# Expert layers: gate and up with tokens stationary and weights moving, the result turned on TensorE, prompts' down product and scatter per expert

### What is the reference?

```python
def expert_choice_ffn(x, w_router, w_gate, w_up, w_down):
    b, n, d = x.shape
    t = x.reshape(b * n, d)
    cap = CAPACITY_FACTOR * (b * n) // N_EXPERTS
    aff = jax.nn.softmax(jnp.einsum('td,de->te', t, w_router).astype(jnp.float32), axis=-1)
    g, idx = lax.top_k(aff.T, cap)
    xe = t[idx]
    hid = jax.nn.silu(jnp.einsum('ecd,edf->ecf', xe, w_gate)) * jnp.einsum('ecd,edf->ecf', xe, w_up)
    ye = jnp.einsum('ecf,efd->ecd', hid, w_down) * g[..., None].astype(x.dtype)
    out = jnp.zeros_like(t).at[idx.reshape(-1)].add(ye.reshape(-1, d))
    return out.reshape(b, n, d)
```

### What was edited?

- Gate and up have the 128 sample tokens of `h_t` stationary and the weights moving, 512 columns at a time, into one bank each (`products`). The 32 prompt tokens stand in each of the four 32-column parts of the array, and each part gets a quarter of gate and up, 256 columns (`prompts`).
- The hidden values come out with tokens on the partitions; they are turned by TensorE transposes (`turn_hidden`, `turn_hidden_prompt`) and copied from PSUM by ScalarE.
- The prompts' down product runs per expert, a quarter of the output columns in each part of the array, and its rows are scattered per expert as quarter rows, 128 of them, to places `4 * token + quarter`. `add_up_rows` and what belongs to it are gone.
- Down weights use two buffers.

```diff
-        pe.transpose(self.tp[1][0:CAP_P, 0:NE], self.at_pf[lo:hi, :], per.ident[lo:hi, lo:hi])
+        for i in range(4):
+            pe.matmul(self.banks[0][i * CAP_P:(i + 1) * CAP_P, 0:4], self.at_pf[lo:hi, :], per.ident[lo:hi, lo + i:hi:4],
+                      start=True, stop=True, skip_group_check=True)
         for m, src in enumerate((self.at_pf[lo:hi, :], self.best[lo:hi, self.chosen])):
-            for i in range(4):
-                last = pe.matmul(self.banks[0][i * CAP_P:(i + 1) * CAP_P, 4 * m:4 * m + 4], src, per.ident[lo:hi, lo + i:hi:4],
+            for q in range(4):
+                last = pe.matmul(self.banks[0][q * CAP_P:(q + 1) * CAP_P, 4 + NE * m:4 + NE * (m + 1)], src, per.ident[lo:hi, lo:hi],
                                  start=True, stop=True, skip_group_check=True)
...
+        for q in range(4):
+            dve.memset(self.quarter[q * CAP_P:(q + 1) * CAP_P, :], float(q))
...
-        dve.tensor_copy(per.at_p[:], self.tp[1][0:CAP_P, 0:NE])
         dve.tensor_copy(per.at_p4[:], self.banks[0][:, 0:4]).then_inc(self.tables_ready, 1)
-        dve.tensor_copy(per.g_p4[:], self.banks[0][:, 4:8])
...
+        dve.tensor_scalar(per.at_q[:], self.banks[0][:, 4:4 + NE], 4.0, self.quarter[:], ALU.mult, ALU.add)
+        dve.tensor_copy(per.g_q[:], self.banks[0][:, 4 + NE:4 + 2 * NE])
...
-    DOWN = Buffers.DOWN
+    DOWN = 2
...
-    NB = NE // BATCH
-    HALF_K = KD // 2
+    HALF_K, HALF_S = KD // 2, CAP_S // 2
+    QUARTER = D // 4
+    LOW, HIGH = slice(0, HALF_S), slice(HALF_S, CAP_S)
...
+        ys = [row(2 + u) for u in range(2)]
+        yp = [row(4)[:, u * QUARTER:(u + 1) * QUARTER] for u in range(2)]
+        gate_p, hid_p = row(4)[:, 2 * QUARTER:3 * QUARTER], row(4)[:, 3 * QUARTER:4 * QUARTER]
...
+        g_sb, hid = s.sb("g_sb", [P, FF]), s.sb("hid", [P, FF])
+        hid_t, act_p, hid_pt = s.sb("hid_t", [P, KF, CAP_S]), s.sb("act_p", [P, QUARTER]), s.sb("hid_pt", [P, KF * CAP_P])
...
+        zp, xq, yq, gp = s.ps("zp"), s.ps("xq"), s.ps("yq"), s.ps("gp")
+        dp = xq[:, QUARTER:2 * QUARTER]
...
+                for e in range(2, NE):
+                    sp.wait_ge(gp_full, e - 1)
+                    weights.load_gate_up(sp, e)
+                    sp.wait_ge(dp_full, e - 1)
                     weights.load_down(sp, e)
...
-                sp.wait_ge(yp_out, 16 * (NE - BATCH))
-                sp.dma_start(prompt_rows, t["x1"][0].rearrange("(n p) d -> p n d", p=P)).then_inc(rows_in, 16)
-                for n in range(PT):
-                    sp.wait_ge(rows_ready, 2 * (n + 1))
-                    sp.dma_start(t["x1"][0][n * P:(n + 1) * P, :], prompt_rows[:, n, :]).then_inc(rows_out, 16)
-                sp.wait_ge(rows_out, 16 * PT)
...
-                    pool.wait_ge(yp_ready, 2 * b + 2)
+                    pool.wait_ge(yp_ready, e + 1)
                     wait(pool, yp_out, 16 * e)
-                    pool.indirect_dma_start(t["x1"][0], bass.IndirectOffsetOnAxis(per.at_p[:, e:e + 1], 0), yp[i * CAP_P:(i + 1) * CAP_P, :], None,
+                    pool.indirect_dma_start(prompt_out, bass.IndirectOffsetOnAxis(per.at_q[:, e:e + 1], 0), yp[e % 2], None,
                                             compute_op=ALU.add).then_inc(yp_out, 16)
...
-                def up_part(e, j):
...
+                def prompts(e, lo, hi):
                     u = e % 2
-                    wait(pe, hid_ready, KF * e + j - 1)
-                    for m, w in enumerate((wg, wu)):
+                    for k in range(lo, hi):
+                        for q in range(4):
+                            w, cols = (wg, wu)[q // 2][u], slice(q % 2 * QUARTER, (q % 2 + 1) * QUARTER)
+                            last = pe.matmul(gp[q * CAP_P:(q + 1) * CAP_P, 0:QUARTER], h_t[u][:, k, CAP_S:SLOTS], w[:, k, cols],
+                                             start=(k == 0), stop=(k == KD - 1), skip_group_check=True)
+                    return last
+
+                def products(e):
+                    u = e % 2
+                    pe.wait_ge(wgu_in[u], 32 * (e // 2 + 1))
+                    pe.wait_ge(hs_ready, 2 * (e + 1))
+                    wait(pe, hid_t_ready, 2 * e)
+                    for w, out, full in ((wg, yq, gate_full), (wu, xq, up_full)):
+                        if w is wu:
+                            wait(pe, yp_ready, e)
                         for k in range(KD):
-                            last = pe.matmul(gu[j % 2][:, m * SLOTS:(m + 1) * SLOTS], w[u][:, k, j * P:(j + 1) * P],
-                                             h_t[u][:, k, :], start=(k == 0), stop=(k == KD - 1))
-                    last.then_inc(gu_full, 1)
-
-                def down_prompt(b):
-                    for half in range(2):
-                        cols = slice(half * BANK, (half + 1) * BANK)
-                        wait(pe, yp_ready, 2 * (b - 1) + half + 1)
-                        for k in range(KF):
-                            if half == 0 and k == KF - 1:
-                                pe.wait_ge(hid_ready, KF * BATCH * (b + 1))
-                            for i in range(BATCH):
-                                last = pe.matmul(dp[half][i * CAP_P:(i + 1) * CAP_P, :], hid[i][:, k, CAP_S:SLOTS], wd[i][:, k, cols],
-                                                 start=(k == 0), stop=(k == KF - 1), skip_group_check=True)
-                        last.then_inc(dp_full, 1)
-
-                def down_sample(e):
-                    i = e % BATCH
-                    for half in range(2):
-                        cols = slice(half * BANK, (half + 1) * BANK)
-                        wait(pe, ys_ready, 2 * (e - 1) + half + 1)
-                        for k in range(KF):
-                            if half == 0 and k == KF - 1:
-                                pe.wait_ge(hid_ready, KF * (e + 1))
-                            last = pe.matmul(dn[half][:], hid[i][:, k, 0:CAP_S], wd[i][:, k, cols], start=(k == 0), stop=(k == KF - 1))
-                        last.then_inc(dn_full, 1)
-
-                def add_up_rows():
-
-                    pe.wait_ge(places_ready, 1)
-                    pe.wait_ge(yp_ready, 2 * NB)
-                    pe.wait_ge(tp_kept, sample_turns(NE - 1, 1) + 1)
-                    for n in range(PT):
-                        for half in range(2):
-                            pe.matmul(sums[2 * n + half][:], places[:, n * P:(n + 1) * P], yp[:, half * BANK:(half + 1) * BANK],
-                                      start=True, stop=True).then_inc(sums_full, 1)
+                            last = pe.matmul(out[:], h_t[u][:, k, 0:CAP_S], w[u][:, k, :], start=(k == 0), stop=(k == KD - 1))
+                        last.then_inc(full, 1)
+                    pe.wait_ge(hp_ready, e + 1)
+                    wait(pe, hid_p_ready, e)
+                    prompts(e, 0, KD).then_inc(gp_full, 1)
+
+                def turn_hidden(e):
+                    pe.wait_ge(hid_ready, e + 1)
+                    for j in range(KF):
+                        last = pe.transpose((zp, yq)[j // 2][:, j % 2 * P:(j % 2 + 1) * P], hid[:, j * P:(j + 1) * P], per.ident[:])
+                        if j % 2:
+                            last.then_inc(hid_full, 1)
+
+                def turn_hidden_prompt(e):
+                    pe.wait_ge(hid_p_ready, e + 1)
+                    for j in range(2):
+                        last = pe.transpose(xq[:, j * HALF_S:(j + 1) * HALF_S], hid_p[HIGH, j * P:(j + 1) * P], per.ident[HIGH, HIGH])
+                    last.then_inc(hid_p_full, 1)
+
+                def down_sample(e, half):
+                    cols = slice(half * BANK, (half + 1) * BANK)
+                    wait(pe, ys_ready, 2 * (e - 1) + half + 1)
+                    for k in range(KF):
+                        if half == 0 and k % 2 == 0:
+                            pe.wait_ge(hid_t_ready, 2 * e + k // 2 + 1)
+                        last = pe.matmul(dn[half][:], hid_t[:, k, :], wd[e % 2][:, k, cols], start=(k == 0), stop=(k == KF - 1))
+                    last.then_inc(dn_full, 1)
+
+                def down_prompt(e):
+                    pe.wait_ge(hid_pt_ready, e + 1)
+                    for k in range(KF):
+                        at = HALF_S * (k % 2) + CAP_P * (k // 2)
+                        for q in range(4):
+                            last = pe.matmul(dp[q * CAP_P:(q + 1) * CAP_P, :], hid_pt[:, at:at + CAP_P], wd[e % 2][:, k, q * QUARTER:(q + 1) * QUARTER],
+                                             start=(k == 0), stop=(k == KF - 1), skip_group_check=True)
+                    last.then_inc(dp_full, 1)
...
-                    pe.wait_ge(wgu_in[e % 2], 32 * (e // 2 + 1))
-                    pe.wait_ge(hs_ready, 2 * (e + 1))
-                    pe.wait_ge(hp_ready, e + 1)
-                    for j in range(KF):
-                        up_part(e, j)
-                        if e + 1 < NE:
-                            if j < 2 and ends_batch(e):
```

(142 more changed lines are left out.)

66 lines of the change are left out of this document (21 added, 45 removed).

### Where does the old version spend its time?

One profiled execution on the slowest core, in us unless ns is written; L12 is line 12 of the kernel. 1 busy time (PEld: TensorE's weight loads), 2 busy tenths in 40 slices (PEclk: granted clock), 3 DMA queues, 4 the chain that ended last, 5 costly groups with the idle time before them and its releaser, 6 DMA issues. The chain is left out here.

```text
span 2181.9 us, 27610 instructions
## 1 busy us (share of the span) xinstructions
PE 2027.1 (93%) x11515; PEld 1430.7 (66%) x11515; DVE 863.0 (40%) x1810; ACT 470.3 (22%) x929; POOL 154.6 (7%) x147
## 2 busy tenths in 40 slices
PE   5999999979999999999799999995998499999998
PEld 2776777755666665443587878783444387878785
DVE  2245445455666664337222222222657522222221
ACT  1222222126665563113000000001222200000000
POOL 0000000000000000001111111111000101111110
PEclk9999999989999999998899999997898699999999
DMA  9201111048444323753767878776221797878782
GB/s 354 94 29 44 43 43 41 25 104 290 176 172 168 136 98 122 264 173 135 268 234 258 305 258 305 248 227 216 99 97 58 277 330 251 302 260 302 261 283 61
DMA packets 159085, 404.29 MB, mean 185 GB/s; under 512 B 12561, under 2 KB 30664, under 8 KB 152818
## 3 DMA queue, kind: packets, MB, share of 16 engines
q1 hardware_dynamic: 142370, 344.30, 43.9%
q0 software_dynamic: 16592, 58.24, 9.3%
HBM read 339.46 MB, written 63.05 MB: 184 GB/s over the span
## 5 line engine op out<-in xcount | busy, mean ns | idle before, releaser
L1970 PE MATMUL experts_gu<-experts_h_t,shared_w_gate 128*128 128x160 f32 x2048 | 303.0, 302 | 4.1 <-issue 4.1
L1970 PEld LDWEIGHTS experts_gu<-experts_h_t,shared_w_gate 128*128 128x128 f32 x2048 | 289.1, 192 | 19.1 <-issue 19.1
L1970 PE MATMUL experts_gu<-experts_h_t,shared_w_up 128*128 128x160 f32 x2048 | 299.7, 300 | 0.0
L1970 PEld LDWEIGHTS experts_gu<-experts_h_t,shared_w_up 128*128 128x128 f32 x2048 | 285.8, 191 | 0.0
L2046 DVE TENSOR_TENSOR experts_hid<-experts_act,experts_gu 128x160 f32<-128x160 f32 x128 | 41.2, 322 | 478.9 <-ACT experts_act L2035 478.9
L1994 PE MATMUL experts_dn<-shared_w_down,experts_hid 128*128 128x512 f32 x512 | 225.9, 594 | 0.0
L523 PE MATMUL proj_cv<-proj_h_t,proj_w_in 128*128 128x256 f32 x960 | 212.4, 379 | 2.6 <-DVE proj_h_t L720 2.6
L2035 ACT ACTIVATE experts_act<-experts_gu 128x160 f32<-128x160 f32 x128 | 38.8, 303 | 813.0 <-PE experts_gu L1970 813.0
L523 PEld LDWEIGHTS proj_cv<-proj_h_t,proj_w_in 128*128 128x128 f32 x960 | 181.8, 191 | 28.6 <-issue 4.7
L1994 PEld LDWEIGHTS experts_dn<-shared_w_down,experts_hid 128*128 128x128 f32 x512 | 94.9, 190 | 113.7 <-issue 113.7
L1008 PE MATMUL attn_sc<-attn_keys_s,attn_q_s 96*128 96x512 f32 (+1 forms) x384 | 154.7, 539 | 3.8 <-DVE attn_pr_t L1141 2.8
(11 more groups left out here) (412 smaller groups left out, 2111.0 us busy)
## 6 DMA issues: line engine op xcount, KB each, us to landing
shared_w_gate<-w_gate_l SPq DMA_DIRECT2D x32, 2048.0 KB, 9.5
shared_w_up<-w_up_l SPq DMA_DIRECT2D x32, 2048.0 KB, 17.3
shared_w_down<-w_down_l SPq DMA_DIRECT2D x32, 2048.0 KB, 22.3
attn_w_mod<-w_mod_l SPq DMA_DIRECT2D x40, 1024.0 KB, 6.6
proj_w_in<-w_in_l SPq DMA_DIRECT2D x3, 2048.0 KB, 19.8
proj_x<-x POOLq DMA_DIRECT2D x10, 512.0 KB, 4.2
shared_w_down<-x SPq DMA_DIRECT2D x10, 512.0 KB, 4.5
layer_room_a<-w_mod_l SPq DMA_DIRECT2D x4, 1024.0 KB, 10.2
```

The source lines that it names most:

```text
L1970: last = pe.matmul(gu[j % 2][:, m * SLOTS:(m + 1) * SLOTS], w[u][:, k, j * P:(j + 1) * P], h_t[u][:, k, :], start=(k == 0), stop=(k == KD ...
```

### How fast was the old version?

| | us |
|---|---|
| median of 3 runs | 2194.54 (2191.77 to 2197.46) |
| the profiled execution, its time | 2183.69 |
| its span in the profile | 2181.9 |
| PE (TensorE matmul) busy | 2027.1 (93%) |
| PEld (TensorE weight load, overlaps PE) busy | 1430.7 (66%) |
| DVE (VectorE) busy | 863.0 (40%) |
| ACT (ScalarE) busy | 470.3 (22%) |
| POOL (GpSimd) busy | 154.6 (7%) |

### What was predicted before the run?

Both expert stages were taken as bound by TensorE's unbroken matmuls; +1.34 us an expert made 43 over 32, plus 4 at batch ends, minus 7 at the ends, net +40 us: 2234 us, range 2202 to 2266.

### Faster or slower?

Run time went up by 2.5%.

| | before | after |
|---|---|---|
| median, us | 2196.0 (4 runs, 2191.77 to 2198.36) | 2248.77 (4 runs, 2247.81 to 2258.66) |
| ratio | | 1.0253 (95%: 1.0219 to 1.0286) |
| profiled execution, us | 2183.69 | 2258.66 |
| PE busy / PEld busy, us | 2027.1 / 1430.7 | 2083.8 / 1157.1 |

The kernel became slower by 52.8 us; 2234 with a range of 2202 to 2266 had been forecast. TensorE is busy 57 us longer, while its weight loads, which overlap the matmuls, are busy 274 us less.

A forecast was written before the change was run, and what follows sets the result against it.

The forecast's parts named there:

- gate and up columns: TensorE's gate and up per expert: 17.24 us instead of 17.39, only 0.15 saved.
- four sample transposes: New on TensorE, turning the samples' hidden rows: four at 0.11 us an expert.
- waiting for ScalarE's copy: TensorE waits for ScalarE's first copy of turned rows: an estimated 0.4 us exposed an expert.
- two half-sized prompt transposes: New on TensorE, turning prompts' hidden rows: two half-sized transposes, 0.59 us an expert together with the samples' four.
- entering and leaving the 32-wide matmuls, twice: On TensorE, about 0.3 us each time, now twice an expert instead of once in four: +0.5 us.
- four 256-column matmuls might fail to overlap: Prompts' gate and up: without full overlap 1 us more an expert, giving 2266 us; no chance of its own given.
- The six batch ends: Three turnings meet two banks without products between: an estimated 4 us added in all.
- The shorter end: After the last down product: 3 to 4 us of 13.3 saved, perhaps as much in layer 0; 7 counted.

The follow-up runs named there:

- the second: The changed kernel run again with no edit, against the old kernel: 2249.4 us beside 2194.8, ratio 1.0257 (1.0204 to 1.031).

### Why the prediction held, and what was mis-sized

The kernel became slower by 2.5% because the turning of the hidden values, which the old layout didn't need, costs TensorE 1.54 us in each ordinary expert and 1.0 in each of the six that end a batch of four, 46 us in all: with the turning left out the kernel took 2205.4 us beside 2187.2 of the old one, against 2248.8 beside 2196.0 with it. The 1.54 us are 0.44 of sample transposes, 0.64 of waiting for their copy and 0.46 of prompt transposes, of which 0.34 is more than their columns need by the estimate above and is put down to a change of the array's width, into parts of 64 rows and back. The two changes into 32-wide parts and back around the prompts' products, 0.34 us for a pair by the kernel with one less and the one with one more, make up most of the rest. The forecast of 2234 us had both causes, and was short in their sizes. The parts of an ordinary expert, old 26.93 us (its quarter of the prompts' down product included, turned prompts not) and new 28.82:

| part, us an expert | forecast | measured | by |
|---|---|---|---|
| gate and up columns | -0.15 | about -0.2 | old trace, 17.39; new trace, 16 times 0.86 and 2048 columns at the same pace |
| four sample transposes | +0.44 | +0.44 | two steps of 0.22 in the new trace; samples' turning left out: 1.08 with the wait |
| waiting for ScalarE's copy | +0.4 | +0.64 | transposes moved ahead of other TensorE work |
| two half-sized prompt transposes | +0.15 | +0.46 | prompts' turning left out as well |
| entering and leaving the 32-wide matmuls, twice | +0.5 | +0.6 | one pair taken away -0.34, one added +0.34; old kernel about 0.05 an expert |
| sum | +1.34 | +1.9 | 28.82 - 26.93 = 1.89; the rows add up to 1.94 |

Point by point:

- That the columns stay the same and the longer matmuls save next to nothing was right. The old kernel's 160-column matmuls already streamed at 0.136 us an instruction, 0.85 ns a column, against 0.84 for 512 columns. The 274 us of weight loads that disappeared had run beside matmuls: loads were busy for 575 us in the old gate and up (289.1 and 285.8), and TensorE stood idle before their 4096 matmul instructions for 4.1 us in all. Taking them away changed the pace by 0.01 ns a column. The prompts' four 32-wide instructions of 256 columns, in a stream of 16 such rounds, took 0.215 us a round where a full-width instruction of 256 columns took 0.221 (the projections' 960 in 212.4 us), so four cost no more than one.
- That four 256-column matmuls might fail to overlap, which would have given 2266 us, didn't come true: 0.215 us a round.
- The wait for the copied transposes was forecast at 0.4 us from a 160-column ScalarE instruction of 303 ns. In the trace the first copy, of 256 columns, takes 384 ns, starts 0.10 us after the transposes end, and the down product starts 0.14 us after it. When the next expert's row transposes ran in the gap, the expert fell by 0.64 us, 0.24 more than forecast.
- The term mis-sized most is the change of width, prompt transposes included: forecast +0.65 us an expert, measured about +1.06, 13 us over 32 experts. The forecast read about 0.3 us for entering and leaving 32-wide matmuls from the old trace and counted two pairs. The price was right: 0.34 us by a kernel with one pair less and by one with one pair more. But the prompts' 64-row transposes, `64*128` in the trace and in the middle of the samples' down product, were put down with their columns alone and cost 0.34 us more than these, which makes them a third pair by their price. In the new kernel's trace the weight load before the first 32-wide matmul of either product, and before the first 64-row transpose, was idle for 0.76 us and started with its matmul (within 0.01 us); between the full-width products it was idle for 0.24 and started 0.43 ahead. Why such a place costs time isn't shown beyond that.
- The six batch ends, where the next four experts' prompt rows are turned as well, cost 1.37 us instead of the old 0.87, about 3 us in all, forecast 4.
- The shorter end was off by 5.4 us. It was forecast at 7 us for both layers and gave 1.6: 13.3 to 11.7 us after the last down matmul in layer 1, nothing in layer 0 (236.1 and 236.2 us from there to layer 1's experts). Layer 1's last data did land earlier, 6.0 us after the last down matmul where the old kernel's landed 9.7 after it, which is the 3 to 4 us forecast; the scatter took 5.0 us from issue to landing and not 9. But GpSimd's DRAIN at the end of the program takes about 4 us in both (3.8 and 4.1). In the old kernel it started 1.5 us before the last data, written by SyncE's queue, had landed; now the last scatter is GpSimd's own, which it waits for, and the DRAIN starts 0.2 us behind its landing. From that landing to the end of the span it is 5.6 us instead of 3.6, which gives 2 us back. The forecast had nothing behind the landing.

By these terms the expert stages lost 63.2 us, the end gained 1.6, and 61.6 should remain, where +40 was forecast: the difference is 0.55 us an expert (18 us), 5.4 at the end, and 1 the other way at the batch ends. The medians say 52.8 in the first comparison (48 to 63 us by its interval) and 54.6 in the second (45 to 68); both intervals hold 61.6. Part of the scatter can be seen in the traces, in stretches whose code doesn't differ. In the seven profiles of the changed kernel and its variants, the same code ahead of the experts ends at 1059.9 us at the earliest (prompts' down product put off) and at 1075.5 at the latest, with a granted clock of 0.84 and 0.77 in the stretch 1000 to 1060. The first expert's gate and up to its down product, 19.4 us in each layer at full clock, took 21.1 and 22.0 in another profile of the same kernel, at 0.92 and 0.88; hence 58.9 us between the stages of one pair of profiles and 63.2 of the other. Runs of both kernels scatter by 7 to 16 us within a comparison, together with the clock (old kernel from 2180.7 us at a mean granted clock of 0.967 to 2198.5 at 0.960; new one from 2243.0 at 0.967 to 2258.6 at 0.958). Over both comparisons the fastest runs of the two kernels differ by 62.3 and the slowest by 60.2. So the medians probably lie lower because of which runs were drawn; that isn't shown, since only profiled runs can be taken apart.

### What carries over to other kernels?

Swapping which operand stands still left the columns of gate and up at 10240 an expert here (64 matmuls of 160; 16 of 512 and eight groups of 256). Before doing it, count them for both forms and compare the pace per column (0.85 and 0.84 ns here); the 274 us of weight loads that went had run beside the matmuls and gave no more than that 0.01 ns a column. The transposed result cost not only its transposes (0.44 us an expert for the samples'), but the copy that TensorE waited for, which other TensorE work placed right behind the transposes hid (0.64 us an expert), and 0.34 us for each excursion into 32-wide parts of the array; the excursion into 64-row transposes cost 0.46 with their columns. Count those excursions, and put them side by side: one pair less gave 0.34 us an expert. And at the end of a program look at what runs behind the last landing and on which engine, not only at when the data land: here it was 5.6 us.

### What was not expected of the hardware?

- Entering and leaving the 32-wide matmuls cost 0.34 us an expert: with one pair taken away an expert fell from 28.82 to 28.48 us (prompts' down product put off), with one added it rose to 29.16 (gate and up product cut in two). The prompts' two 64-row transposes between the halves of the samples' down product cost 0.46 us (27.74 with them, 27.28 with no turning at all), 0.34 more than the estimate of 0.12 for their columns.
- The times of the experts repeat far better than those of the runs: at a granted clock of 1.00, from a layer's second expert on, the ordinary ones took 28.82 or 28.83 us in both layers of both profiles of the new kernel, and the stretch from the first to the last down product 414.6 us in both layers of the old kernel and 445.0 in both layers of these two profiles, while whole runs scatter by more than 10 us with the clock. The trace decided here what run times could not.
- Four 32-wide float32 matmuls of 256 columns side by side took 0.215 us a round, no longer than one of full width (0.221 us in the projections).
- The last scatter of 128 quarter rows landed 5.0 us after its issue, but 5.6 us of the span came behind it, 4.1 of them GpSimd's DRAIN, which in the old kernel (3.8 us) started 1.5 us before the last transfer of another queue had landed.
